# A hybrid decoder layer on eight cores: when the norm weight, the spatial tables and the last output slabs are loaded

**Trace summary.** The page is one execution under the profiler, slowest core; times in us unless marked ns, Lnnn a source line. Parts: engine busy times, 40 slices in busy tenths (PEclk is TensorE's granted clock), DMA queues, the critical chain, the costliest instruction groups (busy, mean ns, idle before and its releaser), DMA issues.

```text
span 833.6 us, 12230 instructions; the slowest of 8 cores (809.6 to 833.6 us)
## 1 busy us (share of the span) xinstructions
PE 700.3 (84%) x4417; PEld 407.2 (49%) x4417; DVE 292.3 (35%) x513; ACT 218.2 (26%) x451; POOL 209.7 (25%) x290
## 2 busy tenths in 40 slices
PE   0278949899999998989959779668897699999995
PEld 0224335456766567655535446445564355444442
DVE  0444544675100203424331233342341256343434
ACT  2141463353112212111112332115841011111112
POOL 5214063202000203635343264422221011000001
PEclk9987768989999999999998899888999699999998
DMA  8706062493230587964694276759506901243432
GB/s 186 240 37 203 0 208 95 78 199 66 53 87 1 88 177 130 177 136 135 155 186 60 26 134 95 127 81 170 118 2 124 235 2 70 101 171 133 176 128 101
DMA packets 41581, 97.77 MB, mean 117 GB/s; under 512 B 2593, under 2 KB 32946, under 8 KB 34226
## 3 DMA queue, kind: packets, MB, share of 16 engines
q0 software_dynamic: 19952, 44.11, 31.9%
q1 hardware_dynamic: 21570, 52.87, 18.9%
HBM read 125.18 MB, written 15.89 MB: 169 GB/s over the span
## 4 chain that ended last, share of the span: by engine, by line
PE 61%; DMA 18%; ACT 6%; issue 5%; POOL 4%; DVE 4%; SPq 1%; DVEq 0%; ACTq 0%; POOLq 0%
PE P L313 21%; PE P L684 15%; PE P L319 11%; DMA ss<-S0f 8%; DMA xf<-xpre 3%; PE P L407 3%; DMA bias_s<-biasS 3%; DMA cv<-cv 2%; PE P L341 2%; PE T L330 1%; DMA S0f<-s 1%; PE P L350 1%; ACT junk L710 1%; POOL Sb L1393 1%; PE P L432 1%
## 5 line engine op out<-in xcount | busy, mean ns | idle before, releaser
L313 PE MATMUL P<-hT,W 128*128 128x384 bf16 x1536 | 269.8, 335 | 0.8 <-DVE branchT L1137 0.7
L313 PEld LDWEIGHTS P<-hT,W 128*128 128x128 bf16 x1536 | 153.6, 101 | 102.3 <-issue 13.4
L684 PE MATMUL P<-wo,branchT 128*128 128x512 bf16 x576 | 124.6, 379 | 0.0
L319 PE MATMUL P<-W,hT 128*128 128x384 bf16 x576 | 97.3, 331 | 0.0
L684 PEld LDWEIGHTS P<-wo,branchT 128*128 128x128 bf16 x576 | 56.3, 98 | 67.5
L319 PEld LDWEIGHTS P<-W,hT 128*128 128x128 bf16 x576 | 56.8, 99 | 37.7 <-issue 2.2
L754 ACT ACTIVATE branchT<-P 128x384 bf16<-128x384 f32 x48 | 23.0, 491 | 121.4 <-PE P L313 121.3
L1223 DVE TENSOR_TENSOR ysl<-P,xres 128x512 f32<-128x512 f32 x36 | 24.9, 691 | 74.7 <-PE P L684 74.7
L330 PE MATMUL T<-ident,x_tok 128*128 128x128 bf16 x128 | 13.0, 275 | 38.5 <-DVE preT L937 19.5
L710 ACT ACTIVATE junk<-xf 128x2048 bf16<-128x2048 f32 x17 | 32.4, 1908 | 31.7 <-DMA xf<-xpre 25.4
L914 ACT ACTIVATE xres<-ysl 128x2048 f32<-128x2048 f32 x8 | 15.3, 1911 | 95.3 <-DVE ysl L1223 95.3
(11 more groups left out here) (184 smaller groups left out, 856.4 us busy)
## 6 DMA issues: line engine op xcount, KB each, us to landing
W<-w_in POOLq DMA_DIRECT2D x14, 1536.0 KB, 14.0
xf<-xpre SPq DMA_DIRECT2D x8, 1024.0 KB, 9.7
xf<-xp SPq DMA_DIRECT2D x8, 1024.0 KB, 6.3
wo<-w_out POOLq DMA_DIRECT2D x4, 2048.0 KB, 25.3
xres<-xp SPq DMA_DIRECT2D x8, 1024.0 KB, 5.3
yp<-ysl SPq DMA_DIRECT2D x8, 1024.0 KB, 4.1
S0f<-s SPq DMA_DIRECT2D x16, 288.0 KB, 4.5
ss<-S0f SPq DMA_DIRECT2D x16, 288.0 KB, 4.7
```

Of the source, the lines that this page charges most:

```text
L313: ins = pe.matmul(P[b][0:m, 0:n], lhsT=w[:, k, c0:c0 + m], rhs=act_T[:, k, t0:t0 + n], start=(k == 0), stop=(k == 15))
L319: ins = pe.matmul(P[b][:, 0:n], lhsT=act_T[:, k, t0:t0 + 128], rhs=w[:, k, c0:c0 + n], start=(k == 0), stop=(k == 15))
L684: ins = pe.matmul(P[b][:, 0:512], lhsT=branchT[:, k, t * 128:(t + 1) * 128], rhs=wo[q][:, k, :], start=(k == 0), stop=(k == 15))
```

**Old kernel.**

| what | value |
|---|---|
| median of 3 runs | 835.99 us |
| profiled execution, its time | 834.6 us |
| profiled execution, span of its slowest core (7) | 833.6 us |
| spans of the 8 cores | 809.6 to 833.6 us |
| TensorE busy | 700.3 us (84%) |
| VectorE, ScalarE, GpSimd busy | 292.3, 218.2, 209.7 us |
| chain of waits: TensorE, DMA, ScalarE, issue | 61%, 18%, 6%, 5% |
| DMA from 0 to 33 us of the span | engines busy 0.88 of the time, 225 GB/s |
| DMA from 622 to 654 us | engines busy 0.70 of the time, 133 GB/s |
| TensorE from 622 to 654 us | 18.65 us busy, granted clock 0.87 |

**Task.**

```python
def spatial_gating(u, v, w_s, b_s):                 # branch A, chunks of 128 positions, 4 groups
    w = jnp.where(tril, w_s, 0)
    mixed = jnp.einsum('hij,bnjhd->bnihd', w, vc) + b_s
    return u * mixed

def mixer_layer(x, mk, mv, s0, norm_w, w_in, a_vnorm_w, a_ws, a_bs, ...):
    h = rmsnorm(x, norm_w)
    a_u, a_v, a_g, b_q, b_k, b_v, b_r, b_g, x_q, x_g = jnp.split(h @ w_in, split_points(), axis=-1)
    a_o = spatial_gating(a_u, rmsnorm(a_v, a_vnorm_w), a_ws, a_bs)
    o_b, s_new = gla(b_q, b_k, b_v, log_a(b_r), s0)          # branch B, gated linear attention
    o_x = memory_attention(x_q, mk, mv)                      # branch X
    branches = jnp.concatenate([a_o * silu(a_g), rmsnorm(o_b) * silu(b_g), o_x * silu(x_g)], axis=-1)
    return x + branches @ w_out                              # then the final RMSNorm
```

**Modification.** At the start the norm's weight moves ahead of the second row tile and gets a semaphore of its own; the first four evictions wait for it alone, and the wait for the other small tables and for GpSimd's constants stands ahead of `gates("p", 0)`. The two f32 tables of spatial weights are no longer loaded there: GpSimd casts them into `WT` and `WTs` by DMA after the eighth row tile, VectorE masks them in place ahead of the prompt attention, and TensorE waits for that ahead of branch A. Late in the kernel GpSimd waits for `wv_b`, `bias_t` and `bias_s` before it issues `wo2` and `wo3`.

```diff
--- before.py
+++ after.py
@@ -174,8 +174,6 @@
 
         area(W0 + 12288)
         x_tok = sb("x_tok", [128, 8, D], BF16)
-        ws_f = sb("ws_f", [128, 4, 128], F32)
-        wss_f = sb("wss_f", [128, 4, 128], F32)
 
 
         area(K0)
@@ -654,6 +652,8 @@
 
 
             wa = [slab("av0"), slab("av1")]
+
+            pe.wait_ge(S["WT"], at("WT", 1))
 
             def mix(t):
                 Wm = WTs if t == 8 else WT
@@ -984,12 +984,11 @@
             dve.wait_ge(S["pm"], at("pm", "zero"))
             for p, (r0, rn) in enumerate(PIECE_ROWS):
                 dve.memset(pm[r0:r0 + rn, p:p + 1], 1.0).then_inc(S["pm"], up("pm", p))
-            dve.wait_ge(S["cdma"], last("cdma"))
-            dve.wait_ge(S["cst"], at("cst", "maskT"))
-            dve.tensor_tensor(out=WT[:], in0=ws_f[:], in1=maskT[:].unsqueeze(1).broadcast_to([128, 4, 128]), op=ALU.mult).then_inc(S["WT"], up("WT", 0))
-            dve.tensor_tensor(out=WTs[:], in0=wss_f[:], in1=maskT[:].unsqueeze(1).broadcast_to([128, 4, 128]), op=ALU.mult).then_inc(S["WT"], up("WT", 1))
+            dve.wait_ge(S["nw"], at("nw"))
             for i in range(4):
                 features(i)
+            dve.wait_ge(S["cdma"], last("cdma"))
+            dve.wait_ge(S["cst"], at("cst", "blockmask"))
             gates("p", 0)
             for i in range(4, 8):
                 features(i)
@@ -1173,6 +1172,11 @@
                 dst = branchT[:, 12 + h, g * 512:(g + 1) * 512]
                 dve.tensor_tensor(out=dst, in0=P[bank_of["xo", g, h]][:], in1=dst, op=ALU.mult).then_inc(S["xpg"], up("xpg", g, h))
 
+
+            dve.wait_ge(S["ws"], last("ws"))
+            for i, wt in enumerate((WT, WTs)):
+                dve.tensor_tensor(out=wt[:], in0=wt[:], in1=maskT[:].unsqueeze(1).broadcast_to([128, 4, 128]), op=ALU.mult).then_inc(S["WT"], up("WT", i))
+
             for n in range(9):
                 f = share(FILL_X, 9, n)
                 if n < 8:
@@ -1311,6 +1315,8 @@
                 if i == 0:
                     pool.wait_ge(S["cst"], at("cst", "mhalf"))
                 rows(i)
+            pool.dma_start(out=WT[:], in_=dr["wsT"]).then_inc(S["ws"], up("ws", 0, by=16))
+            pool.dma_start(out=WTs[:], in_=dr["wsTs"]).then_inc(S["ws"], up("ws", 1, by=16))
             for i in range(8, 17):
                 rows(i)
             for name in ("q", "v0", "v1"):
@@ -1460,6 +1466,8 @@
                 pool.tensor_tensor(out=Pn[:].rearrange("p (h n) -> p h n", h=4), in0=Pf[t % 2][:].rearrange("p (h n) -> p h n", h=4),
                                    in1=ars[:, t, :].unsqueeze(2).broadcast_to([128, 4, 256]), op=ALU.mult).then_inc(S["Pn"], up("Pn", t))
             pool.wait_ge(S["xp_pv"], at("xp_pv", 1, 3))
+            pool.wait_ge(S["wv"], at("wv"))
+            pool.wait_ge(S["bias"], last("bias"))
             load_out(2)
             load_out(3)
             for t in range(9):
@@ -1498,14 +1506,12 @@
                 sp.dma_start(out=xf[i % 3][:], in_=src[t * 128:(t + 1) * 128, :]).then_inc(S[f"x{i % 3}"], up(f"x{i % 3}", i, by=16))
 
             load_rows(0)
+            sp.dma_start(out=normw[:], in_=dr["normw"]).then_inc(S["nw"], up("nw", by=16))
             load_rows(1)
-            sp.dma_start(out=normw[:], in_=dr["normw"]).then_inc(S["cdma"], up("cdma", "normw", by=16))
             load_rows(2)
             sp.dma_start(out=memw[:], in_=dr["memw"]).then_inc(S["cdma"], up("cdma", "memw", by=16))
             sp.dma_start(out=wo_b[:], in_=dr["b_onorm_w"].partition_broadcast(128)).then_inc(S["cdma"], up("cdma", "wo", by=16))
             sp.dma_start(out=bwa[:], in_=dr["bwa"]).then_inc(S["cdma"], up("cdma", "bwa", by=16))
-            sp.dma_start(out=ws_f[:], in_=dr["wsT"]).then_inc(S["cdma"], up("cdma", "ws", by=16))
-            sp.dma_start(out=wss_f[:], in_=dr["wsTs"]).then_inc(S["cdma"], up("cdma", "wss", by=16))
             for i in range(3, 17):
                 load_rows(i)
```

**Forecast.** From 126 us on TensorE was taken as nearly always the last waited for, apart from some stretches on transfers. 836 - 11 (gap at stage A's head) - 1 (slow stretch) - 2 (start) = 822 us, range 815 to 829.

**Outcome.** The kernel now needs 1.6% less time.

The changed kernel took 823.25 us (median; 819.97 to 824.34), the kernel before 836.28 us in the runs beside it: ratio 0.9843 (95% interval 0.9806 to 0.9879), 13 us faster. The 836.28 us is the median of four runs, one of which (906.69 us) fell into a slower state of the chip, and the ratio leaves that run out. The profiled execution of after took 819.97 us, its slowest core (5) had a span of 818.9 us. The prediction had said 822 us.

What follows compares the result with a forecast made beforehand.

Steps and rivals of the forecast that it cites:

- The table lands early: Head of stage A: with the slabs issued behind the tables, `bias_s` lands like `bias_t`, near 638.5 us.
- GpSimd's own wait: Head of stage A: GpSimd, held until the tables land, issues slabs (1.12 us), then works out the first rstd (about 1.2).
- The slow stretch after the gap: The 32 matmuls behind TensorE's idle time in stage A, 7.55 us against 5.36 later: less idling may save about 1 us.
- the gap: TensorE's 13.36 us of idling at the head of stage A: it resumes near 642.9 instead of 654.0, saving 11 us.
- The start: Kernel start: the fourth row tile, which TensorE awaits through `x_tok` at 39.60 us, comes 2 us earlier.
- the early norm weight: Kernel start: buys nothing by itself, since VectorE's first evictions near 17 us were not the last wait.
- the two spatial tables leaving the queue: Kernel start: 0.52 MB less ahead of the fourth row tile, worth 2 us at 225 GB/s.
- The rival named in the prediction: Head of stage A: residual rows keep `bias_s` at 21 us, held-back rstd adds 2.4; 838 us without start gain; no own chance.

**Why the prediction was right.**

It forecast 822 us (815 to 829) and 823.25 us was measured, 13 us below the 836.28 us of before. The main cause is the one it named: two weight slabs for the output projection no longer share the DMA engines with a small table that branch A needs first.

**The table lands early, and TensorE stops waiting for it.** The prediction said that the sample rows' bias table would land like its neighbour, 7 us after its issue; it landed after 7.7 us, before it was 21.2. The prediction put the first mix (the product of the scaled v with the spatial weights) 11 us earlier; from the first product of v to the first mix the profiled cores took 13.3 us instead of 23.9, 10.6 less. In the mean of the 8 cores TensorE's idle time there fell from 12.0 to 1.8 us. Moving the slabs alone gave a mean of 2.2 us and a time ratio of 0.9892 (0.9808 to 0.9977); keeping the slabs in place and moving the residual rows, the other traffic on the table's queue, left the table at 20.9 us and the kernel at 837.15 us. On the eight cores the table landed 5.7 to 8.5 us after its issue in the two kernels with late slabs, and 16.3 to 26.8 us in the two with early ones. So it is the slabs, and that is shown.

How they delay it is read from the traces only. In the kernel before, from 637.9 us, when the neighbouring table (`bias_t`) had landed, to 652.4 us, the DMA view of core 7 counts the packets of the two queues like this:

```profile
q0 software_dynamic: 143, 2.08, 84.5%
q1 hardware_dynamic: 144, 0.44, 12.7%
```

(Packets, MB and share of the 16 engines' time; q0 carries the slabs, q1 nearly the table alone.) The queues moved one packet each in turn, 143 to 144, and a packet of q0 was 14.5 KB in the mean, one of q1 3.1 KB (2.08 MB over 143, 0.44 MB over 144). With the residual rows held back the counts from 642.4 to 656.6 us were 155 and 141. The first slab landed 21.5 us after its issue at 630.80, at 652.3, and the table at 652.4: together, although the slab moves 2,048 KB and the table 384. The Trainium skill, "DMA: Bandwidth & Descriptors", section "Queues, rings and completion order", says that each DMA engine takes turns between the queues with work, a whole packet at a time. The counts of the packets that the profile records agree with that; no run here changed the packet sizes.

The neighbour, issued 0.46 us earlier, got through because the slabs had hardly begun: from 631.5 to 637.9 us q0 moved 30 packets and q1 296. The prediction took the neighbour's 7 us as the price of a table with the slabs out of the way, and that held.

**GpSimd's own wait.** The prediction charged it with 2.4 us, since the first rstd now comes after the tables and two issues. The rstd was ready 2.5 us after GpSimd's wait ended (640.81 - 638.29), and that is nearly all of the 2.73 us that TensorE still idles there. The prediction's terms (the table at 638.5, 1.12 us, 1.2 us) add up to 640.8 for VectorE's start and not to the 641.5 that it gives; counted from the first product of v, 11.4 us were forecast and 11.9 measured, because the table landed about a microsecond later than assumed. Working out the first rstd ahead of the wait was not tried.

**The slow stretch after the gap.** About 1 us was expected back. In the kernel before, the 32 matmuls behind the gap were these:

```profile
655.10 7.55 PE L319 MATMUL P<-W,hT 128*128 128x384 bf16 x32
```

They took 5.36 us instead of 7.55 on the profiled cores, and the time from the first mix to the first output product fell from 44.6 to 43.1 us in the mean: 1.5 us. The granted clock behind the gap was 0.65 before (654 to 662 us, following 13.36 us of idling), so TensorE ran a part of that stretch at the lower of its two clock levels, and 1.00 after (642 to 648 us, following 2.73). It is not a sure gain: two of the eight cores after, and four of eight with the slabs moved alone, still took 44.3 to 45.7 us where the others took 42.7 to 42.9. The length of the gap alone does not decide it: in the changed kernel the matmuls behind a gap of 3.39 us took 5.36 us (core 1), behind one of 2.25 us 6.74 (core 3). What does stays open.

**The start: right mechanism, too small a size.** The prediction said that the early norm weight buys nothing and that the two spatial tables leaving the queue bring the fourth row tile 2 us forward. What waits for that tile is the first decay product, TensorE's first matmul for the decay gates. With the weight alone moved, VectorE evicted from 16 us on and the first decay product stayed at 41.8 us in the mean of the cores; with the tables alone moved, VectorE still waited until 26 us and the product came at 39.5 us. ScalarE began with the fourth row tile at 32.6 us in the mean before, at 32.7 with the weight alone moved, at 30.4 with the tables alone and at 30.0 with both. So both parts of the statement hold, and 2.2 to 2.7 us were measured for 2 predicted. The early weight has a price that nothing here waits for: with it ScalarE began with the second row tile at 16.8 to 18.5 us in the mean, without it at 12.1 to 12.5.

As a share of the kernel's time the term was too small: the tables alone gave 0.9953 (0.9926 to 0.9980) and the whole start alone 0.9936 (0.9898 to 0.9974), 4 to 5 us. In between I had held the opposite, that most of this gain is lost in stages that wait for transfers, because the profiles of before and after stand only 0.6 us apart at the prompt attention. The other profiles suggest that this profile of before was an early one: three more with the tables in the early queue reach that stage at 562.6 to 563.0 us, three without at 556.8 to 558.1. Over all seven the lead is 2.7 us at the first decay product and 4.5 us at the prompt attention (561.8 against 557.3). This is one profile of each kernel, and those with early tables scatter by 4 us; whether the lead really grows on the way, and why, stays open.

**The sum.** The forecast was 11 us for the gap, 1 for the slow stretch and 2 for the start, 14 in all; 13 us (10 to 16) were measured. Made alone, the late loading of the slabs gave 9 us (2 to 16) for the 12 forecast, and the change at the start 5 us (2 to 8.5) for the 2: by these values one term was too large and the other too small, and that the total came so close is in part luck. The profiles give more for the late part: in the mean of the cores the gap shrank by 10.2 us and the slow stretch by 1.5, which with 4 to 5 for the start is about 3 us more than the whole. The intervals are too wide to settle this. The rival named in the prediction, that the table still lands after 21 us because of the residual rows, did not happen.

**What to carry to other kernels.**

When a small table and a large load are issued in the same microsecond, ask which of them is needed first, and hold the large one until the small one has landed if it has time to spare: here the slabs were wanted some 50 us later, and the table at once. Where an engine waits for several small tables at the start, look for the transfer that the end of the stage really waits for; opening the gate brought the first product behind it no earlier, taking half a megabyte from ahead of that transfer gave 4 us. And compare stages over all cores and more than one profile before saying that a gain was lost on the way.

**What the runs showed of the hardware that was not expected.**

The two cores of a pair (0 and 1, 2 and 3, and so on) seldom end together: in the runs of the kernel before they stood 14 to 15 us apart in the median, and which of the two was late changed from run to run. In the profile of before the stretch of 16 sample states took about 82 us on cores 0, 2, 4 and 6 and 89 on the other four. The Trainium skill, "HBM Reference", section "Specifications (TRN2)", says that the cores of such a pair share the bandwidth of one HBM domain; whether that is the reason no run here tests. The time of the kernel is that of its latest core, so beside the mean a stage should be read on the late cores too.
